# A fused two-block network with mixtures of experts: the expert stage with both experts' products taken in turn, in column halves

## What was changed

- The weights of a step (gate, up or down, of both experts) are loaded as a pair into one of three buffers used in turn. A matrix of 1024 or 512 rows is laid out so that each partition holds neighbouring rows: runs of 16 KB a partition, where before they were 2 KB (gate and up) or 4 KB (down).
- `project` alternates between the experts, one product of A (columns 0 to 63 of the array, partitions 0 to 63 of PSUM) and then one of B (columns 64 to 127), for every slice of the sum. In the third expert part the whole hidden width 1024 is done in one pass, with each weight matrix split in two loads.
- The gather takes the tokens as the stationary operand and the one-hot matrix as the moving one, and so gives transposed rows directly. The turning of gathered rows and its copies are gone.
- Order of TensorE's steps in a pass: gate, give back, up, gather, hidden rows, gates, down. The next pass begins after the copies of the down products.

```diff
                 act.wait_ge(turned, m + 1)
-                nc.scalar.activation(hn[:, t, q * 512:(q + 1) * 512], K.ps[:, m, :], ACT.Copy).then_inc(taken, 1)
+                nc.scalar.activation(hn[:, t, :, q * 64:(q + 1) * 64], K.ps[:, m, :].rearrange("p (j k) -> p k j", k=KT),
+                                     ACT.Copy).then_inc(taken, 1)
...
-    W = [[K.slot(6 + 3 * b + j) for j in range(3)] for b in range(2)]
-    down = [w[2].rearrange("p k t -> p (k t)").rearrange("p (k t) -> p k t", t=D) for w in W]
     half = [slice(b * SEATS, (b + 1) * SEATS) for b in range(2)]
+    W = [[K.arena[:, 6 + 2 * r + b, :] for b in range(2)] for r in range(3)]
...
+    GATE, UP, OUT, BACK = 0, H, 4, 6
+    GATHER = 2 if H == 1 else 6
+    gate_steps, up_steps, down_steps = ([j * H + c for c in range(H)] for j in range(3))
+    NS3 = 3 * H
+    pe_names = ([f"w{s}" for s in gate_steps] + [f"back{d}" for d in range(KT)] + [f"w{s}" for s in up_steps] + ["gather0", "gather1"]
+                + [f"hid{q}" for q in range(H)] + ["gates"] + [f"w{s}" for s in down_steps])
+    act_names = [f"silu{q}" for q in range(H)] + ["x0", "x1"] + [f"hid{q}" for q in range(H)] + ["gates", "y0", "y1"]
+    dve_names = ["next", "now", "gate", "take", "give"] + [f"acc{d}" for d in range(KT)] + [f"hid{q}" for q in range(H)]
...
+                for s in range(NS3):
+                    sp.wait_ge(pe_s.sem, pe_s.at(f"w{s - 3}", i) if s >= 3 else pe_s.at(f"w{s + NS3 - 3}", i - 1))
+                    src = (wg, wu, wd)[s // H]
+                    for b in range(2):
+                        whole = src(i, b)
+                        rows = whole.shape[0] // P
+                        part = rows // H
+                        piece = whole.rearrange("(p k) n -> p k n", k=rows)[:, (s % H) * part:(s % H + 1) * part, :]
+                        sp.dma_start(W[s % 3][b].rearrange("p (k n) -> p k n", k=part), piece).then_inc(w_in[s % 3], 16)
...
+            def arrived(i, s):
+                pe.wait_ge(w_in[s % 3], (i * H + s // 3) * 32 + 32)
+                pe.sem_inc(rounds, 1)
+            def project(s, to, lhs, depth, width):
+                part, c = depth // H, s % H
+                w = [W[s % 3][b].rearrange("p (k n) -> p k n", k=part) for b in range(2)]
+                for k in range(part):
+                    for q in range(width // 512):
+                        for b in range(2):
+                            last = mm(K.ps[half[b], to + q, :], lhs[:, c * part + k, half[b]], w[b][:, k, q * 512:(q + 1) * 512],
+                                      start=(c == 0 and k == 0), stop=(c == H - 1 and k == part - 1))
+                last.then_inc(pe_s.sem, 1)
+            def gather(q):
+                for k in range(4):
+                    for t in range(TT):
+                        last = mm(bank(GATHER + q)[:, k * SL:(k + 1) * SL], hn[:, t, 4 * q + k, :], take[:, t, :],
+                                  start=(t == 0), stop=(t == TT - 1))
+                return last
...
+            def one(i):
+                pe.wait_ge(act_s.sem, act_s.before(i))
+                for s in gate_steps:
+                    arrived(i, s)
+                    project(s, GATE, xg, KT, F)
+                for d in range(KT):
+                    pe.wait_ge(dve_s.sem, dve_s.at(f"acc{d - 2}", i) if d >= 2 else dve_s.at(f"acc{d + 6}", i - 1))
+                    give_back(d)
+                for s in up_steps:
+                    arrived(i, s)
+                    project(s, UP, xg, KT, F)
+                pe.wait_ge(dve_s.sem, dve_s.at(f"acc{KT - 1}", i))
                 for q in range(2):
...
+                    gather(q).then_inc(pe_s.sem, 1)
+                for q in range(H):
+                    pe.wait_ge(dve_s.sem, dve_s.at(f"hid{H - 1}", i))
+                    for k in range(4):
+                        last = nc.tensor.transpose(bank(GATE + q)[:, k * P:(k + 1) * P], hid[:, (4 * q + k) * P:(4 * q + k + 1) * P],
+                                                   K.ident[:, :])
                     last.then_inc(pe_s.sem, 1)
...
+                for t in range(TT):
+                    last = nc.tensor.transpose(bank(UP)[:, t * P:(t + 1) * P], give[:, t, :], K.ident[:, :])
+                last.then_inc(pe_s.sem, 1)
+                pe.wait_ge(act_s.sem, act_s.at(f"hid{H - 1}", i))
+                for s in down_steps:
+                    arrived(i, s)
+                    project(s, OUT, hidT, FK, D)
...
             def one(i):
...
+                act.wait_ge(pe_s.sem, pe_s.at(f"w{gate_steps[-1]}", i))
+                for q in range(H):
+                    nc.scalar.activation(sg[:, q * 512:(q + 1) * 512], bank(GATE + q), ACT.Silu).then_inc(act_s.sem, 1)
+                for q in range(2):
+                    act.wait_ge(pe_s.sem, pe_s.at(f"gather{q}", i))
+                    copy(cols(q), bank(GATHER + q)).then_inc(act_s.sem, 1)
+                for q in range(H):
+                    act.wait_ge(pe_s.sem, pe_s.at(f"hid{q}", i))
+                    copy(hidT[:, 4 * q:4 * q + 4, :].rearrange("p k s -> p (k s)"), bank(GATE + q)).then_inc(act_s.sem, 1)
                 act.wait_ge(pe_s.sem, pe_s.at("gates", i))
...
+                copy(back, bank(UP)).then_inc(act_s.sem, 1)
+                act.wait_ge(pe_s.sem, pe_s.at(f"w{down_steps[-1]}", i))
                 for q in range(2):
...
+                    copy(yrow[:, q * 512:(q + 1) * 512], bank(OUT + q)).then_inc(act_s.sem, 1)
             loop(act, n, one)
         @block.vector
...
                 v.tensor_copy(nxt, K.places[:, :, bass.ds(i * 2 + 2, 2)]).then_inc(dve_s.sem, 1)
                 v.tensor_copy(now, K.places[:, :, bass.ds(i * 2, 2)]).then_inc(dve_s.sem, 1)
                 v.tensor_copy(gate, K.gates[:, :, bass.ds(i * 2, 2)]).then_inc(dve_s.sem, 1)
-                dve.wait_ge(pe_s.sem, pe_s.before(i))
+                dve.wait_ge(pe_s.sem, pe_s.at("gates", i - 1))
                 dve.wait_ge(dve_s.sem, dve_s.at("gate", i))
                 take_seats(nxt).then_inc(dve_s.sem, 1)
                 for t in range(TT):
...
                         last = v.tensor_scalar(give[:, t, half[b]], seats, now[:, t, b:b + 1],
                                                gate[:, t, b:b + 1], ALU.is_equal, ALU.mult)
                 last.then_inc(dve_s.sem, 1)
-                for c in parts:
-                    dve.wait_ge(act_s.sem, act_s.at(f"silu{c}", i))
-                    v.tensor_tensor(hid, sg, bank(1), ALU.mult).then_inc(dve_s.sem, 1)
-                    if c == 0:
-                        for d in range(KT):
-                            dve.wait_ge(pe_s.sem, pe_s.at(f"back{d}", i))
-                            v.tensor_tensor(acc[:, d, :], acc[:, d, :], bank(6 + d % 2), ALU.add).then_inc(dve_s.sem, 1)
+                for d in range(KT):
+                    dve.wait_ge(pe_s.sem, pe_s.at(f"back{d}", i))
+                    v.tensor_tensor(acc[:, d, :], acc[:, d, :], bank(BACK + d % 2), ALU.add).then_inc(dve_s.sem, 1)
+                dve.wait_ge(pe_s.sem, pe_s.at(f"w{up_steps[-1]}", i))
+                dve.wait_ge(act_s.sem, act_s.at(f"silu{H - 1}", i))
+                for q in range(H):
+                    w = 512 // FK
+                    out = hid.rearrange("p (k j) -> p j k", k=FK)[:, q * w:(q + 1) * w, :]
+                    v.tensor_tensor(out, sg[:, q * 512:(q + 1) * 512].rearrange("p (j k) -> p j k", k=FK),
+                                    bank(UP + q).rearrange("p (j k) -> p j k", k=FK), ALU.mult).then_inc(dve_s.sem, 1)
             loop(dve, n, one)
             for d in range(KT):
                 dve.wait_ge(pe_s.sem, pe_s.before(n) + d + 1)
-                v.tensor_tensor(acc[:, d, :], acc[:, d, :], bank(6 + d % 2), ALU.add).then_inc(dve_s.sem, 1)
+                v.tensor_tensor(acc[:, d, :], acc[:, d, :], bank(BACK + d % 2), ALU.add).then_inc(dve_s.sem, 1)
...
     token_form(K)
     pick = [lambda i, b, name=name: K.ins[name][l][bass.ds(i * 2 + b, 1)].rearrange("a d f -> (a d) f")
             for name in ("moe_wgate", "moe_wup", "moe_wdown")]
-    experts(K, NE // 2, 1, *[lambda i, b, part, of=of: of(i, b) for of in pick])
+    experts(K, NE // 2, 1, *pick)
     seatless(K, pick)
...
     route_tokens(K)
     ins = K.ins
-    def up(name):
-        return lambda i, b, part: ins[name][0][bass.ds(i * 2 + b, 1)].rearrange("a d f -> (a d) f")[:, part * DE:(part + 1) * DE]
-    def down(i, b, part):
-        return ins["w_e_down_2"][0][bass.ds(i * 2 + b, 1)].rearrange("a d f -> (a d) f")[part * DE:(part + 1) * DE, :]
+    pick = [lambda i, b, name=name: ins[name][0][bass.ds(i * 2 + b, 1)].rearrange("a d f -> (a d) f")
+            for name in ("w_e_gate_2", "w_e_up_2", "w_e_down_2")]
     token_form(K)
-    experts(K, NE2 // 2, FF2 // DE, up("w_e_gate_2"), up("w_e_up_2"), down)
+    experts(K, NE2 // 2, FF2 // DE, *pick)
     add_normed(K, K.slot(2), K.slot(3), K.vs("ffn_post"), mod[:, 40:48, 0], X)
```

(69 more changed lines are left out.)

## The program it belongs to

```python
def expert_choice_ffn(h, w_router, w_e_gate, w_e_up, w_e_down):
    cap = EC_FACTOR * length // N_EXPERTS_2            # 64 tokens an expert
    aff = jax.nn.softmax((h @ w_router).astype(jnp.float32), axis=-1)
    top_aff, top_idx = lax.top_k(jnp.swapaxes(aff, 1, 2), cap)
    xe = jax.vmap(lambda hb, ib: hb[ib])(h, top_idx)
    hid = jax.nn.silu(einsum('becd,edf->becf', xe, w_e_gate)) * einsum('becd,edf->becf', xe, w_e_up)
    ye = einsum('becf,efd->becd', hid, w_e_down) * top_aff[..., None]
    # ye is added back to the rows of the tokens it came from

# the first two expert parts, for every expert e and the tokens xb it was given:
hb = jax.nn.silu(xb @ w_gate[e]) * (xb @ w_up[e])
y = hb @ w_down[e]                                     # times the gate, added back to the tokens
```

## The kernel as it stood

| | |
|---|---|
| time, median of 3 runs | 6293.67 us (6289.52 to 6301.94) |
| span of the profiled execution | 6278.8 us |
| PE busy | 5120.2 us (82%) |
| L1333 (gate and up products), PE | 1248.9 us, 3072 records |
| L1362 (down products), PE | 589.6 us, 1536 records |
| L1314 (give back), PE | 334.3 us, 688 records |
| L1304 (gather), PE | 311.0 us, 688 records |
| DMA queue | 788.81 MB, 35.3% of 16 engines |

### Profiler output for the unedited kernel

The page is one execution under the profiler, slowest core; times in us unless marked ns, Lnnn a source line. Parts: engine busy times, 40 slices in busy tenths (PEclk is TensorE's granted clock), DMA queues, the critical chain, the costliest instruction groups (busy, mean ns, idle before and its releaser), DMA issues. The chain is left out here.

```text
span 6278.8 us, 52914 instructions
## 1 busy us (share of the span) xinstructions
PE 5120.2 (82%) x20330; PEld 2500.9 (40%) x20330; DVE 1663.1 (26%) x3413; ACT 891.7 (14%) x1549; POOL 0.2 (0%) x4
## 2 busy tenths in 40 slices
PE   2587377776999997889879999965894678599998
PEld 2532366643333332334433333343443633333332
DVE  7812633422111111013221111113007610211111
ACT  0001111112111112122121111122102210200001
POOL 0000000000000000000000000000000000000000
PEclk9998788987999998875679999977897789799999
DMA  8620000003666650100046666521120021087774
GB/s 322 228 80 15 4 0 0 0 27 136 240 240 240 236 192 28 54 28 0 27 155 233 232 237 240 187 69 35 43 67 1 1 80 49 9 318 274 277 275 150
DMA packets 396549, 790.14 MB, mean 126 GB/s; under 512 B 19408, under 2 KB 104528, under 8 KB 396448
## 3 DMA queue, kind: packets, MB, share of 16 engines
q1 hardware_dynamic: 396448, 788.81, 35.3%
HBM read 786.68 MB, written 2.10 MB: 126 GB/s over the span
## 5 line engine op out<-in xcount | busy, mean ns | idle before, releaser
L1333 PE MATMUL ps<-arena 128*64 128x512 f32 x3072 | 1248.9, 594 | 4.3 <-ACT arena L1373 4.3
L335 PE MATMUL ps<-arena 128*128 128x512 f32 (+1 forms) x2560 | 1074.7, 583 | 184.0 <-DMA arena<-in_w_in 51.5
L335 PEld LDWEIGHTS ps<-arena 128*128 128x128 f32 x2560 | 501.1, 197 | 755.5 <-issue 566.6
L1333 PEld LDWEIGHTS ps<-arena 128*64 128x64 f32 x3072 | 398.7, 137 | 786.6 <-issue 786.6
L1362 PE MATMUL ps<-arena 128*64 128x512 f32 x1536 | 589.6, 595 | 6.2 <-ACT arena L1373 6.2
L1438 DVE TENSOR_TENSOR arena<-arena,ps 128x512 f32<-128x512 f32 x48 | 33.0, 687 | 1170.0 <-ACT arena L1389 1170.0
L1314 PE MATMUL ps<-arena 128*128 128x512 f32 x688 | 334.3, 618 | 7.2 <-ACT arena L1373 3.5
L1304 PE MATMUL ps<-arena 128*128 128x512 f32 x688 | 311.0, 606 | 30.7 <-DVE small L1426 30.7
L1362 PEld LDWEIGHTS ps<-arena 128*64 128x64 f32 x1536 | 188.4, 137 | 368.5 <-issue 368.5
L1373 ACT ACTIVATE arena<-ps 128x512 f32<-128x512 f32 x340 | 180.7, 599 | 1080.3 <-PE ps L1304 559.5
L1414 DVE TENSOR_SCALAR arena<-arena,small 128x64 f32<-128x64 f32 x344 | 59.9, 250 | 794.7 <-PE ps L1362 758.6
(11 more groups left out here) (337 smaller groups left out, 4693.2 us busy)
## 6 DMA issues: line engine op xcount, KB each, us to landing
arena<-in_moe_wgate SPq DMA_DIRECT2D x64, 2048.0 KB, 9.6
arena<-in_moe_wup SPq DMA_DIRECT2D x64, 2048.0 KB, 14.4
arena<-in_moe_wdown SPq DMA_DIRECT2D x64, 2048.0 KB, 8.4
arena<-in_w_e_gate SPq DMA_DIRECT2D x32, 2048.0 KB, 7.9
arena<-in_w_e_up SPq DMA_DIRECT2D x32, 2048.0 KB, 12.8
arena<-in_w_e_down SPq DMA_DIRECT2D x32, 2048.0 KB, 8.7
arena<-in_ada_w SPq DMA_DIRECT2D x24, 2048.0 KB, 12.3
arena<-in_w_in SPq DMA_DIRECT2D x36, 1024.0 KB, 7.7
```

Source lines behind the costliest of these rows:

```text
L335: mm = nc.tensor.matmul(K.ps[:, b * 4 + m, 0:tok], wb[b][:, k, m * P:(m + 1) * P], rhs[:, k, :], start=(k == 0), stop=(k == kt - 1))
L1333: last = mm(K.ps[half[b], j, :], xg[:, k, half[b]], W[b][j][:, k, :], start=(k == 0), stop=(k == KT - 1))
```

## Measured

New time over old: 0.8855, so faster.

| | before | after |
|---|---|---|
| time, median | 6291.6 us (6280.65 to 6301.94, 4 runs) | 5573.06 us (5564.17 to 5576.28, 4 runs) |
| span of the profiled execution | 6278.8 us | 5573.6 us |
| a pass of the first two expert stages | 53.37 us | 38.84 us |
| a pass of the last expert stage | 91.2 us | 59.9 us |

The ratio is 0.8855, 95% interval 0.884 to 0.887: 718 us faster. The passes are read from one first Silu of a pass to the next. They give 32 x 14.53 = 465 us and 8 x 31.3 = 250 us, 715 in all, so the gain lies within the loops of the expert stages.

What follows compares the result with a forecast made beforehand. TensorE was taken to bound the expert stages, with loads level in the last. Passes of 44 us against 52.9 and 67 against 90.5 save 32 x 9 + 8 x 24 = 480 us: about 5,810 us, between 5,690 and 5,960.

Steps and rivals of the forecast that it cites:

- The main cause: Expert stages: alternating projection records run side by side; a pass of 96 falls from about 41.3 to 20.6 us.
- The forecast's own terms for the old pass: Expert pass before: projections 41.3 us, giving back 7.9, gather 7.0, turning rows 1.1, transposes 1.2.
- The rival: Expert stages: alternating halves do not overlap steadily, projections stay at 41 us, some 6,500 us; chance of slower 0.05.
- the gather's term: Gather in each expert pass: 64 records of 128 columns, each with a 0.19 us weight load, 12.3 us.
- The loads in the last stage: Last expert stage: 25.17 MB at 400 GB/s need about 64 us, level with TensorE, so 67 us a pass.
- TensorE's sum for a pass: Last expert stage: projections, giving back, gather, transposes and waits sum to 65 us a pass against 90.5.
- The passes before: Old expert passes, from load rates: 52.9 us at 238 GB/s in the first two stages, 90.5 at 278 in the last.

## Looking back

### Why the prediction was right in its mechanism and wrong in its size

The forecast was 5,810 us with 5,690 to 5,960 as its range; the kernel takes 5,573. The direction and the cause were right, the gain was 718 us instead of 480.

**The main cause, and it was forecast.** A record of an expert product uses only 64 of the 128 columns of TensorE's array, A's the first half and B's the second. When records of both halves stand near each other in the program, they run side by side, and 32 of them take 7.0 us instead of 12.2. With the alternation undone and all the rest of the change kept, the kernel took 6279.8 us, 0.14% less than before the change; with the alternation alone put into the old kernel it took 5631.1. So 658 us of the 718 come from the order of the products alone. That it is the column halves, and not the change of PSUM bank from one product to the next, is shown by the down step of the kernel with the alternation undone: its products of one expert change banks each time, and it takes 12.26 us, as long as the gate step, whose products stay in one bank. The Trainium skill, TensorEngine Tiling (Array Packing), under Tiling Modes, says that different tiles can load weights and multiply in parallel; the trace agrees, with two loads of 64 columns every 0.43 us where there had been one. The forecast had read this from one place in the old trace, where the last records of one pass and the first of the next start in pairs, 0.06 us apart. A short stretch in which something already happens can show what it costs when it happens all the time.

**What the same reading implied and the forecast left out.** It put the projections of an old pass at 96 x 0.43 = 41.3 us. But the halves already met three times a pass, and each meeting overlapped: the projections of an old pass, from the first down product to the next giving back, took 36.4 us:

```profile
1936.45 11.00 PE L1362 MATMUL ps<-arena 128*64 128x512 f32 x29
...
1948.20 24.68 PE L1333 MATMUL ps<-arena 128*64 128x512 f32 x61
1972.81 7.87 PE L1314 MATMUL ps<-arena 128*128 128x512 f32 x16
```

The forecast's own terms for the old pass (41.3, 7.9, 7.0, 1.1 and 1.2 us) add up to 58.5 us against the 52.9 it had worked out from the loads. This did no harm, because the saving was taken from the 52.9 and not from the 41.3.

**The rival did not come.** The stated danger was that the halves would not overlap steadily and the kernel would take some 6,500 us. All three steps of a pass took 7.0 to 7.1 us, at the full granted clock of 1.00 (2.4 GHz).

**The step that failed: the gather's term.** The forecast gave 64 records x 0.19 us = 12.3 us, the duration of one 128x128 weight load. The gather took 7.2 us from its start to the start of the transposes. The duration of a record is not its pace: one load lasts 0.196 us on average, but 2752 of them are busy 318.2 us, a new one every 0.116 us, because they overlap one another. The trace of before had shown it in the transposes: 8 of them, each with a load of its own, took 1.1 us, which the forecast itself used. It had shown it for products of this very form too, ahead of the expert stages:

```profile
1305.05 0.97 PEld L821 LDWEIGHTS ps<-arena 128*128 128x128 f32 x8 [0.95 <-issue]
1305.06 1.15 PE L821 MATMUL ps<-arena 128*128 128x128 f32 x8 [0.76 <-ACT arena L763]
```

Eight loads of 128 x 128 are through in 0.97 us. The error is 5.1 us a pass, 32 x 5.1 = 163 of the missing 238 us in the first two stages alone. With the gather cut into products of 64 columns, twice as many, the kernel took 5901.2 us: between products of 64 and of 128 columns the time went with the number of products and their loads, not with the columns streamed. What sets the 0.113 us of a record at 128 columns stays open: a quarter of the 0.43 us that 512 columns take is 0.107, so the columns would fit as well as the loads. The Trainium skill, TensorE: Matmul & The Clock Gate, under LDWEIGHTS, gives the number of columns divided by 1.2 as the nanoseconds of a load, by which 128 columns take an estimated 107. The measured pace of 116 ns is near it, and the duration in the rows, 196 ns, is not.

**The loads in the last stage.** The forecast put TensorE's sum for a pass there at 65 us and the loads, 25.17 MB at the 400 GB/s of the old bursts, at about 64, and took 67 because the two were level. The pass took 59.9 us, TensorE's own chain, and the queue kept up with it at 423 GB/s. Both terms had to be smaller for that: with the gather alone put right TensorE's sum is 60 us, and loads at 400 GB/s would have held the pass at 63 (25.17 MB / 400 GB/s). The 7.1 us a pass make 57 us over 8 passes. With runs of 2 and 4 KB put back the rate was 410 GB/s, the pass 61.4 us and the kernel 5591.9 us, 19 us more. Some 12 of these lie in the passes of the last stage; the first two stages, whose loads need only 324 GB/s, kept their 38.8 us. Longer runs count only where the loads are level with TensorE.

**The passes before.** They were worked out from the rate of the loads, 52.9 and 90.5 us; the timeline gives 53.4 and 91.2. That is 21 us more to save. With 163 and 57 it makes 241 us, the missing 238 within rounding.

**Where the rest of the change lies.** Against the old kernel with the alternation alone, the full change is 58 us faster. It loses 1.05 us a pass in the first stages (38.84 against 37.8, over 32 passes 34 us): the transposed gather saves the turning of rows, but each pass now begins only after both row copies, a wait of 1.4 us. It gains some 8.2 us a pass in the last stage (59.9 against about 68.1, over 8 passes 66 us), where the old loads and buffers made TensorE wait 5.3 us a pass for gate weights and run some 2.6 us a pass longer behind these waits, mostly at a granted clock below full. Of these 8.2 us the step from runs of 4 KB to 16 KB is 1.5; how the other 6.7 divide between the ring of three buffers and the step from 2 KB to 4 KB for gate and up stays open. The first pass of each stage gains more than the later ones (43.7 us against 49.1 in the first stage), some 15 us in all. Without the alternation the same parts came to 9 us: 31 us lost in the first stages and 41 gained in the last, and the gain there is mostly that the halves meet nine times a pass instead of six.

### What to carry to other kernels

If products fill only half of the array's columns and come from two independent sums, put the records of the two halves next to each other in the program; here blocks of two products were nearly as good as single ones (7.1 us a step against 7.0), blocks of four made a step a quarter longer (8.9), and "all of A, then all of B" lost nearly everything (12.2). To price many small products, take a stretch where they follow each other and divide its time by their count, rather than take the duration of one record. When TensorE's side shrinks, look again at the loads: their rate and their buffers, worth next to nothing before, can decide the stage that moves the most bytes in a pass. And when the parts of an old pass add up to more than the pass took, something in it already overlaps.

### What the runs showed of the hardware that was not expected

- TensorE does not start products strictly in the order of the program when they go to different column halves. With all 16 records of A ahead of those of B, B's first load stands beside A's 13th, and a step took 12.2 us instead of 13.7. Blocks of 8 records gave 8.9 us a step and blocks of 4 gave 7.1, which fits a reach of about four records. In the old kernel a record of the next pass started at 1947.34 us, ahead of one of the pass before at 1947.71.
- Weight loads of full width overlap one another in the trace: 0.196 us each, a new one every 0.116 us on average.
- One core's queue read 423 GB/s from HBM over 240 us with runs of 16 KB, and 410 with runs of 4 KB. The old kernel with the alternation, with runs of 2 KB for gate and up and 4 KB for down, read 370 over 200 us, at a share of 0.99 of the DMA engines.
- After most waits of 2.5 to 2.9 us for weights the granted clock was below full (0.61 in the 4 us behind one of them), and 64 records took 15.3 to 15.7 us instead of 14.0.
